# Rewoven instruction orders, one ring of five banks for VectorE, and weights streamed in 8 KB rows

### Which function is being tuned?

```python
h = rmsnorm(x, norm1_g)
q, k, v, u = split(h @ w_in)                     # 512, 128, 128, 512 columns
o_attn = windowed_gqa(q, k, v, sink_logits)      # 8 heads of 64, 2 key heads, window 128, blocks of 128
o_pool = pool_mixer(u, pool_w, pool_scale)       # centred means over 2, 4, 8, 16 tokens, minus the token
gates = sigmoid(h @ w_gate + b_gate)             # 2 x 1024 columns
merged = gates[:, 0] * (o_attn @ w_branch[0]) + gates[:, 1] * (o_pool @ w_branch[1])
x = x + merged @ w_out
h2 = rmsnorm(x, norm2_g)
scores = per head and half: (h2 @ w_query) @ sub_keys.T    # 8 heads, 2 halves, 128 keys
top 16 of each half -> 256 sums -> best 16 of 16384 experts per head, softmax of their sums
x = x + sum over the 128 chosen: gelu(u_e . h2) * gate * v_e
out = rmsnorm(x, norm_final_g)
```

### Which lines change?

- Start: the query columns of the input weights come in two halves, each with its own semaphore. ScalarE does one small square root ahead of the first norm. The input weights lie in another region, so that the first tile's logit inputs and values are loaded inside the first stage, at tile 4, instead of after it.
- Banks: the logits (two banks) and VectorE's other inputs (three banks) share one ring of five. The logit heads alternate between the two key heads; the products with the values alternate between the two output halves.
- Pooling: the three bands of tokens become the own tile and 16 edge rows.
- Streams: gate, output and key weights are laid out so that each half of a slot is one row of 8 KB in each partition (before: pieces of 1 KB).
- Orders: the routes lag one less, and VectorE's loop ends one turn earlier; ScalarE divides before the second key product, and the softmax of experts leaves the middle of the probability copies. The gating of the first four-chunk group stands behind most of the last four routes, and the first eight sums of the expert products behind all of them.
- Scatter: the cells of all dense routes are kept (before: a ring of eight), and GpSimd takes the heads in an order that alternates between tiles.

```diff
@@ -167,13 +168,14 @@
                 return region[:, at[0] - n:at[0]] if dt is F32 else region[:, at[0] - n:at[0]].bitcast(dt)
             return take
 
-        win_sb = region1[:, 0:KC * 1280].rearrange("p (k n) -> p k n", k=KC)
+        win_sb = region2[:, 6144:6144 + KC * 1280].rearrange("p (k n) -> p k n", k=KC)
         wb_sb = region3[:, 0:2 * AC * D].rearrange("p (b k n) -> p b k n", b=2, k=AC)
...
@@ -254,14 +259,28 @@
                     sp.dma_start(ident[:, :], identity).then_inc(const_in, 16)
                     sp.dma_start(gain[:, :], norm1_g.partition_broadcast(P)).then_inc(const_in, 16)
                     for part, (at, n) in enumerate(IN_PARTS):
-                        sp.dma_start(win_sb[:, :, at:at + n], w_in[:, at:at + n].rearrange("(k p) n -> p k n", p=P)
-                                     ).then_inc(win_in[part], 16)
                         if part == 0:
+                            sp.dma_start(win_sb[:, 0:4, at:at + n],
+                                         w_in[0:4 * P, at:at + n].rearrange("(k p) n -> p k n", p=P)
+                                         ).then_inc(win_first, 16)
+                            sp.dma_start(win_sb[:, 4:8, at:at + n],
+                                         w_in[4 * P:8 * P, at:at + n].rearrange("(k p) n -> p k n", p=P)
+                                         ).then_inc(win_in[part], 16)
                             load_fold(0)
+                        else:
+                            sp.dma_start(win_sb[:, :, at:at + n],
+                                         w_in[:, at:at + n].rearrange("(k p) n -> p k n", p=P)
+                                         ).then_inc(win_in[part], 16)
                     for t in range(1, TILES):
                         sp.wait_ge(h_ready, t)
                         sp.dma_start(xin[:, :], x[rows(t), :]).then_inc(x_in, 16)
                         load_fold(t)
+                        if t == TILES - 4:
+                            sp.wait_ge(pads_out, 6 * 16)
+                            for stored in (qT_out, kT_out, v_out, u_out):
+                                sp.wait_ge(stored, 16 * 2)
+                            load_logit_inputs(sp, 0)
+                            load_values(sp, 0)
                         if t == TILES - 3:
...
                             sp.dma_start(pw_sb, pool_w.rearrange("p (g n) -> p g n", g=GROUPS)).then_inc(pool_in, 16)
                             sp.dma_start(ps_sb, pool_scale).then_inc(pool_in, 16)
@@ -270,12 +289,8 @@
                             sp.dma_start(wb_sb[:, b, :, :],
                                          w_branch[b * ATT:(b + 1) * ATT, :].rearrange("(k p) n -> p k n", p=P)
                                          ).then_inc(wb_in, 16)
-                    sp.wait_ge(pads_out, 6 * 16)
                     for stored in (qT_out, kT_out, v_out, u_out):
                         sp.wait_ge(stored, 16 * TILES)
-                    by_dve.filled(sp, TILES - 1, 0)
-                    load_logit_inputs(sp, 0)
...
@@ -338,6 +353,7 @@
                     by_act.open(act)
                     fold.open(act)
                     act.wait_ge(eps_ready, 1)
+                    nc.scalar.activation(small[:, 15:16], small[:, 14:15], ACT.Sqrt)
                     measure(0)
...
@@ -403,9 +419,11 @@
                 def _(pe):
                     def project(t, ring, place, part):
                         at, n = IN_PARTS[part]
-                        pe.wait_ge(win_in[part], 16)
+                        pe.wait_ge(win_first if part == 0 else win_in[part], 16)
                         bank = ring.claim(pe, t, place)
                         for k in range(KC):
+                            if part == 0 and k == 4:
+                                pe.wait_ge(win_in[0], 16)
                             last = nc.tensor.matmul(bank[:, 0:n], hT[:, k, :], win_sb[:, k, at:at + n],
...
@@ -473,12 +491,13 @@
         FIRST = DENSE * CHUNKS
         SPARSE = TILES - DENSE
         STEPS = 24
-        CELLS = 8
+        CELLS = FIRST
+        SCATTER_TILES = (0, 0, 0, 0, 0, 1, 0, 1, 0, 1, 2, 1, 2, 1, 2, 1, 2, 3, 2, 3, 2, 3, 1, 3, 2, 3, 0, 3, 1, 3, 2, 3)
         SWITCH = 3
 
 
         take = carve(region2)
-        stream = [take(KC * BANK).rearrange("p (k n) -> p k n", k=KC) for _ in range(SWITCH)]
+        stream = [take(KC * BANK) for _ in range(SWITCH)]
         h2T_dense_at = take(KC * DT)
...
@@ -519,7 +538,7 @@
                 if 0 <= t < TILES:
                     if kind in ("key", "gate", "out"):
                         stream_order.append((kind, t, c))
-                    if kind in ("gate", "out", "branch"):
+                    if kind in ("gate", "out", "branch", "logit"):
                         bank_order.append((kind, t, c))
                     else:
...
@@ -597,10 +617,10 @@
         x1_ready, h2_ready = sem("x1_ready"), sem("h2_ready")
         sumsq1_ready, rms1_ready, rstd1_ready = (sem(n) for n in ("sumsq1_ready", "rms1_ready", "rstd1_ready"))
         x1_out, h2_out = sem("x1_stored"), sem("h2_stored")
-        logits = Ring(psum[0:2], sem("logits_full"), sem("logits_free"), QH)
-        b_dve = Ring(psum[2:5], sem("b_dve_full"), sem("b_dve_free"), 3)
+        b_dve = Ring(psum[0:5], sem("b_dve_full"), sem("b_dve_free"), 5)
         turns = Ring(psum[5:8], sem("turns_full"), sem("turns_free"), 3)
         EXPS = QH + 1
+        LOGIT_HEADS = (0, 4, 1, 5, 2, 6, 3, 7)
 
...
@@ -684,18 +704,12 @@
                             b_dve.filled(sp, 0, bank_at[kind, t, c])
                     kind, t, c = stream_order[n]
                     to, arrived = stream[n % SWITCH], stream_in[n % SWITCH]
-                    if kind == "key":
-                        for i in range(2):
-                            sp.dma_start(to[:, :, i * 2 * N_KEYS:(i + 1) * 2 * N_KEYS],
-                                         wp_d[rows(2 * c + i), :].rearrange("p (k n) -> p k n", k=KC)
-                                         ).then_inc(arrived, 16)
-                    else:
-                        of = w_gate if kind == "gate" else w_out
-                        for i in range(2):
-                            at = c * BANK + i * BANK // 2
-                            sp.dma_start(to[:, :, i * BANK // 2:(i + 1) * BANK // 2],
-                                         of[:, at:at + BANK // 2].rearrange("(k p) n -> p k n", p=P)
-                                         ).then_inc(arrived, 16)
+                    for i in range(2):
+                        if kind == "key":
+                            of = wp_d[rows(2 * c + i), :]
+                        else:
+                            of = (w_gate if kind == "gate" else w_out)[rows(c), i * 2 * D:(i + 1) * 2 * D]
+                        sp.dma_start(to[:, i * 2 * D:(i + 1) * 2 * D], of).then_inc(arrived, 16)
 
                 def store_residual(t):
...
@@ -801,8 +815,8 @@
             @block.gpsimd
             def _(pool):
                 pool.wait_ge(cleared, 16 * TILES)
-                heads = sorted((t * 4 + hd, t, hd) for t in range(DENSE) for hd in range(PEER_HEADS))
-                for _, t, hd in heads:
+                for place, t in enumerate(SCATTER_TILES):
+                    hd = SCATTER_TILES[:place].count(t)
                     r, s = t * CHUNKS + hd // CH, hd % CH
...
@@ -839,13 +853,13 @@
 
                 def attend(t):
                     pe.wait_ge(qk_in, 32 * t + 32)
-                    for hd in range(QH):
+                    for n, hd in enumerate(LOGIT_HEADS):
                         g, c = divmod(hd, 4)
                         half = slice(g * HEAD_DIM, (g + 1) * HEAD_DIM)
-                        bank = logits.claim(pe, t, hd)
+                        bank = b_dve.claim(pe, 0, bank_at["logit", t, n])
                         nc.tensor.matmul(bank[:, 0:CW], mix_qT[half, c, :],
                                          kw[half, :, :].rearrange("p b n -> p (b n)"), start=True, stop=True
-                                         ).then_inc(logits.full, 1)
+                                         ).then_inc(b_dve.full, 1)
 
                 def turn_probs(t):
...
@@ -857,21 +871,22 @@
                         last.then_inc(turns.full, 1)
 
                 def pool_means(t):
-                    pe.wait_ge(vu_in, 32 * t + 32)
+                    pe.wait_ge(vu_in, 64 * t + 64)
                     pe.wait_ge(band_in, 16 * (1 + (t > 0) + (t == TILES - 1)))
                     bank = turns.claim(pe, 0, turn_at["pool", t, 0])
                     for g in range(GROUPS):
-                        for b in range(3):
-                            last = nc.tensor.matmul(bank[:, g * P:(g + 1) * P], uw[:, b, g * P:(g + 1) * P],
-                                                    band_sb[:, b, g, :], start=(b == 0), stop=(b == 2))
+                        part = slice(g * P, (g + 1) * P)
```

(143 more changed lines are left out.)

12 lines of the change are left out of this document (3 added, 9 removed).

### What does the profiler show before the change?

How to read it: one execution, slowest core, us unless ns; L and a number is a source line. 1 busy time by engine, 2 the same in 40 slices (tenths; PEclk the granted TensorE clock), 3 DMA queues, 4 the chain that set the end, 5 groups by cost and what they waited for, 6 DMA issues and landing times.

```text
span 2952.2 us, 23794 instructions
## 1 busy us (share of the span) xinstructions
PE 2791.4 (95%) x7224; PEld 1301.2 (44%) x7224; DVE 2239.1 (76%) x4371; ACT 548.9 (19%) x1496; POOL 1365.8 (46%) x1083
## 2 busy tenths in 40 slices
PE   6998998989889979899999999999999999999996
PEld 4654444444444434344444444444444444444442
DVE  0002258898988788888888888888888788888888
ACT  2223312212222112111111211111111111111112
POOL 1110006677777765144544454544445454445453
PEclk9998999999999989999999999999999999999998
DMA  8999776856868668499999999999999999999997
GB/s 312 350 382 334 245 248 196 269 171 207 254 194 270 188 229 307 179 402 393 411 419 404 419 415 416 413 397 415 408 418 407 414 416 414 399 412 413 415 401 277
DMA packets 343295, 1006.24 MB, mean 341 GB/s; under 512 B 34880, under 2 KB 207040, under 8 KB 258048
## 3 DMA queue, kind: packets, MB, share of 16 engines
q0 software_dynamic: 94496, 555.81, 46.5%
q1 hardware_dynamic: 232160, 415.35, 39.7%
q10 hardware_dynamic: 16512, 33.55, 2.9%
HBM read 939.61 MB, written 65.01 MB: 340 GB/s over the span
## 4 chain that ended last, share of the span: by engine, by line
PE 46%; POOL 16%; DMA 16%; DVE 12%; issue 9%; ACT 1%; SPq 0%; DVEq 0%; POOLq 0%; ACTq 0%
PE bank L945 17%; PE bank L958 16%; POOL expert_gate_scratch L814 14%; DMA region<-in_peer_uv,chosen 13%; PE bank L409 4%; PE bank L937 3%; DVE region L1395 3%; DVE region L1380 2%; POOL region L829 1%; DVE region L1424 1%; DMA expert_gate_scratch<-region 1%; DMA region<-in_w_in 1%; PE bank L927 1%; PE bank L888 1%; PE bank L908 1%
## 5 line engine op out<-in xcount | busy, mean ns | idle before, releaser
L829 POOL DMA_INDIRECT region<-in_peer_uv,chosen x512 | 826.3, 1614 | 934.9 <-DVE region L1395 786.4
L945 PE MATMUL bank<-region 128*128 128x512 f32 x2048 | 890.0, 595 | 14.1 <-ACT region L1082 13.3
L958 PE MATMUL bank<-region 128*128 128x512 f32 x2048 | 884.4, 592 | 2.9 <-DVE region L1412 2.9
L1380 DVE CUSTOM_DVE_ANT_0 region<-region 128x1024 f32<-128x1024 f32 x512 | 612.2, 1219 | 163.9 <-DMA region<-in_peer_uv,chosen 163.8
L814 POOL DMA_INDIRECT expert_gate_scratch<-region x512 | 509.6, 995 | 436.0 <-DVE region L1346 227.5
L1395 DVE SCALAR_TENSOR_TENSOR region<-region,coef 128x1024 f32<-128x1024 f32 x512 | 655.7, 1281 | 9.2
L945 PEld LDWEIGHTS bank<-region 128*128 128x128 f32 x2048 | 390.4, 191 | 508.7 <-issue 490.4
L958 PEld LDWEIGHTS bank<-region 128*128 128x128 f32 x2048 | 389.0, 190 | 493.0 <-issue 489.0
L1074 ACT ACTIVATE gelu<-dots 128x2 f32<-128x2 f32 x256 | 52.1, 204 | 1325.9 <-DVE dots L1380 1325.8
L937 PE MATMUL bank<-region 128*128 128x512 f32 x512 | 227.7, 598 | 5.3 <-issue 5.3
L927 PE MATMUL bank<-region 128*128 128x512 f32 x512 | 225.8, 595 | 3.1 <-ACT region L1047 3.1
(11 more groups left out here) (137 smaller groups left out, 1748.3 us busy)
## 6 DMA issues: line engine op xcount, KB each, us to landing
region<-in_w_gate SPq DMA_DIRECT2D x64, 1024.0 KB
region<-key_weight_scratch SPq DMA_DIRECT2D x64, 1024.0 KB
region<-in_peer_v SPq DMA_DIRECT2D x64, 1024.0 KB, 10.3
region<-in_peer_u_t SPq DMA_DIRECT2D x64, 1024.0 KB, 14.5
expert_gate_scratch<-region ACTq DMA_DIRECT2D x8, 4096.0 KB, 21.9
region<-in_w_out SPq DMA_DIRECT2D x32, 1024.0 KB
region<-expert_gate_scratch SPq DMA_DIRECT2D x128, 256.0 KB, 14.8
region<-in_bias_table SPq DMA_DIRECT2D x8, 1536.0 KB, 9.3
```

The costliest lines, as they stand in the source:

```text
L829: pool.indirect_dma_start(rows_uv[:, n % RING, :], None, peer_uv[:, :], bass.IndirectOffsetOnAxis(chosen[:, n:n + 1], 0)).then_inc(rows_in ...
L945: last = nc.tensor.matmul(bank[:, 0:DT], u_rows[c % NU][:, k, :], h2T_dense[:, k, :], start=(k == 0), stop=(k == KC - 1))
L958: last = nc.tensor.matmul(bank[:, :], a_rows[c % NA][:, t * P:(t + 1) * P], v_rows[c % NV][:, half * BANK:(half + 1) * BANK], start=(q == ...
L1380: nc.vector.tensor_tensor_reduce(out=row, in0=row, in1=h2_now[s % 2], scale=1.0, scalar=0.0, op0=ALU.mult, op1=ALU.add, accum_out=dots[:, ...
```

### How fast was the old version?

| | |
|---|---|
| median of three executions | 2957.44 us |
| profiled execution, own time | 2953.99 us |
| its span | 2952.2 us |
| TensorE busy | 2791.4 us (95%) |
| VectorE busy | 2239.1 us (76%) |
| GpSimd busy | 1365.8 us (46%) |
| ScalarE busy | 548.9 us (19%) |
| mean granted TensorE clock | 0.976 |

### What happened to the run time?

The edit saved 0.65% of the run time.

The changed kernel takes 2931.3 us (median of five, 2930.24 to 2933.39) against 2952.58 us for the kernel before in the same rounds. The ratio is 0.9935, with a 95% interval of 0.992 to 0.995. It is faster, by 21 us between the medians and by 0.65% in the ratio, so within 2%; 2876 us was forecast, with 2840 to 2925 as the range. One of the five executions of the kernel before took 10125.46 us, which does not move its median. The profiled execution has a span of 2929.5 us against 2952.2.

What follows compares the result with a forecast made beforehand. The prediction held that TensorE, busy 2791 of 2952 us, sets the end, and that only its idle time ahead of 1236 us can be recovered: 2957 − 8 − 10 − 55 − 8 = 2876 us, range 2840 to 2925.

Steps and rivals of the forecast that it cites:

- start: First projections, behind a 31 us landing of the input weights: half the weights now suffice, 8 us off.
- boundary to the second stage: Before the first gate product: bias table and logit inputs load earlier, partly returning as a gate-weight wait; 10 us off.
- the layer loop: TensorE's 83 us idle between 454 and 1148 us: new order and five banks recover 55 us.
- the handover to the experts: Up to 1236 us: VectorE has one route of about 18 us less, but gates first experts later; 8 us off.
- The rival that only the order was bad: From the experiments: the norm's late place sets the turn; moving it saves 45 us or more; no chance given.
- a case of the other side: VectorE's last four routes precede the expert banks' opening: TensorE idles 40 us more, middle yields only 20; 2977 us.
- Rows of 8 KB: Weight streams: 8 KB rows shorten transfers at a DMA share of only 0.71, so they add little.

### Why the forecast had the direction right and the size wrong

The forecast was 2876 us (range 2840 to 2925) and the changed kernel took 2931.3. The forecast took 81 us off in four terms; the traces show 23, the timed runs 21. Behind each term stands what the traces show: start 8 (2), boundary to the second stage 10 (6), the layer loop 55 (25), the handover to the experts 8 (9 in the other direction). The direction came out right, but not by the mechanism that was to bring most of it.

**Main cause: VectorE is the full engine in the layer loop, and the change takes almost no work off it.** The prediction read VectorE (600 us busy of 694) and TensorE (611 of 694) as about equally full, and took the idle time of both as waits for each other, 55 us of which a better order would win back. That is the step that failed. Of the 13 us in which VectorE is not busy in a full turn of 120.4 us (from the logits of one tile to those of the next), the profile names only 5 as waits; the other 8 lie in small gaps between some 320 instructions, and they were still 8 in the changed order. VectorE's real load was about 116 of 120. Two runs show that it sets the turn of the changed kernel, 118.5 us. With half of the key products' contraction taken out, 10 to 13 us of TensorE's work in a turn, the turn stayed at 118.1 to 118.7 us. With the sums over experts chosen twice taken from VectorE (28 us a turn) it fell to 98.9, and the kernel to 0.977 of the kernel before, where the changed kernel is at 0.9935. The rival that only the order was bad is out as well: with the norm 12 steps earlier in VectorE's order the wait of 11.8 us for it shrank to about 3.5, but 8.5 us of waiting for VectorE came up elsewhere, and the full turn gained 2.1 us.

**The named waits of TensorE were the wrong thing to sum.** The prediction took the 28, 24 and 23 us in which TensorE waited for transposed probabilities, merged tiles and branch products as what there was to win. They went almost entirely: with another 5 us behind ScalarE's division, 79.7 us became 5.7. But TensorE's waits in the loop are 83 us again, 56.5 of them for VectorE's norm, and 21.0 for copies on ScalarE that stand behind a wait for VectorE. When another engine sets the pace, waits of this one only tell where it meets it. In the full turns the work that TensorE saved (105.8 to 101.2 us busy) became waiting too.

**What the loop did gain.** From the first gate product to the transposes of the last normed tile the gain is 25 us (7.7 to 32.4 us ahead). The largest part is the turn from the logits of tile 6 to those of tile 7, which fell by 10.6 us (120.4 to 109.8). The routes start one earlier, so VectorE does 69.0 us in the turn of tile 2, where it did 49.5 and idled, and 99.4 instead of 105.5 in that of tile 6, into which one route with the sums over experts chosen twice fewer falls. The turns of tiles 1 and 2 fell by 2.7 us each; TensorE fills them, and its logits alone take 2.8 us less there (6.3 to 3.5). About 2 us come from each of the three full turns. This is read from the traces; neither the routes nor the logits were put back by themselves.

**Start and boundary:** 18 us were forecast and 8 came. The half of the weights on which the first product now waits brought it forward by 3.2 us (16.2 to 13.0), of which 0.8 is VectorE's first norm (11.0 to 10.2), but the later parts of the weights landed hardly sooner: the next wait for them grew from 1.9 to 4.6 us, and the first logits came only 2.1 us earlier. At the boundary the bias table left the chain. What holds the first gate product in both kernels is its weights: the last arrival counted on their semaphore is at 240.2 us before and 232.5 after, 0.1 us ahead of the product (240.3 and 232.6).

**Handover:** 8 us less were forecast and 9 more came. The prediction had named the loss (the last routes precede the opening of the expert banks) as a case of the other side, at 40 us, and left it out of the sum. TensorE waited 13.0 us for VectorE to open the banks of the expert products. With them opened at step 60 of the last 96 route steps the wait was 3.6 us and the second group's products started 12 us earlier, 10 of them from this.

**Rows of 8 KB:** that they would add little was right. With pieces of 1 KB put back and all orders kept, 2935.5 us stand against 2932.7 for the changed kernel in the same rounds, and the turns are the same.

**GpSimd's scatter** was the other engine that could have set the turn before: in a full turn its 92 scatters filled the 120 us (91 busy and 29 in the pauses between them), and the changed kernel leaves it 12 us of waiting for VectorE. But no instruction of VectorE waits for a scatter in the turns of either kernel. What came late by it was only the read-back of the table at the handover: VectorE waited 6.0 us for it before, and none is named after.

The Trainium skill, Perfetto Trace Analysis, section "Identifying the Most-Contended Engine", calls the engine with the highest occupancy the most contended one, and for TensorE puts other measures in place of matmul busy time. By busy time over the span it would be TensorE here (94% against 76% for VectorE). In a full turn of the changed kernel VectorE is ahead (106.6 us busy against 101.2 of 118.0), and the runs agree with this reading by turn. The same page, section "DMA Optimizations", says that transfers under 2 KB have a significant overhead each, and calls larger ones the primary optimization where HBM utilization is high and the DMA binds. The trace agrees on the transfers: the DMA share of a full turn fell from 0.70 to 0.61, and was 0.70 again with the pieces of 1 KB. Here the DMA did not bind.

### What carries over to other kernels?

Before a new order is priced, find the engine whose busy time plus the small gaps between its instructions fills the turn; a new order there is worth little more than the waits that the profile names on it (5 us of 120 here), and the waits of the other engines mostly changed their names. What helped is work taken off that engine; work moved into a turn where it is idle, as the earlier routes did for tile 2, is the likely source of part of the gain. The cheapest test is a pair of runs: take work from one engine, then from the other, and see which of them moves the turn.

### What did the runs show of the hardware?

- Logits whose heads alternate between the two halves of 64 partitions run side by side on TensorE: eight heads took 6.30 us in the kernel before and 3.46 us after, for the same 16 matmul records, which start in pairs within 0.02 us where TensorE had a bank free for both. Behind the waits of the full turns, at a lower granted clock, they took 4.0 to 5.0. One tile before and one after (start us, us, engine, line, operation, count):

```profile
693.30 6.30 PE L846 MATMUL bank<-region 64*128 64x384 f32 x16
```

```profile
271.33 3.46 PE L860 MATMUL bank<-region 64*128 64x384 f32 x16
```

  The Trainium skill, TensorE: Matmul & The Clock Gate, section "Why this matters for your kernels", says that small contractions placed in different row groups run concurrently, and the trace agrees (a factor of 1.8 for two).
- The chain of the kernel before ran through the GpSimd scatter for most of a turn, and in the kernel after it runs through VectorE. Yet the turn hardly changed, from 120.4 to 118.5 us. The chain is followed back from the end and names one engine, here the one whose last scatter ended at 1160.4 us, just ahead of the read-back; VectorE's own work in the turn was as long. The rows that lead, for a turn before and one after, and GpSimd's idle time in the turn before:

```profile
by line: POOL expert_gate_scratch L814 75.4%; issue 25.2%; POOLq L811 0.0%
```

```profile
POOL expert_gate_scratch L814 <- issue: 29.4, 92, 1.6
```

```profile
by line: DVE region L1362 7.7%; DVE again L1365 7.6%; DVE region L1359 7.6%; issue 7.2%; DVE region L1251 6.8%; DVE region L1300 4.4%; DVE found L1305 4.1%; DVE region L1294 4.1%; DVE topi L1249 3.9%; DVE topi L1255 3.9%; PE bank L860 3.2%;
```

- Loads of 1 MB in pieces of 1 KB took longer to issue. Six of them for the first gate weights took 14.3 us to issue in pieces of 1 KB and 3.6 in rows of 8 KB, with the same orders (17.9 in the kernel before). In the full turns, where two are issued at a time, it was 1.0 to 1.2 us before against 0.8 after, and the time of the kernel did not show it. The issues with 1 KB and with 8 KB (start us, us, queue, count):

```profile
223.23 14.26 SPq L717 DMA_DIRECT2D region<-in_w_gate  x6
```

```profile
223.06 3.63 SPq L712 DMA_DIRECT2D region<-in_w_gate  x6
```

- The granted clock of TensorE in a full turn is lower the more TensorE idles in it: 0.94 with 106 us busy of 120 before, 0.92 with 101 of 118 after, 0.86 and 0.87 with 88 to 91 of 118 when its work was cut. With no idle time at all it was 0.98 in one case (98.9 of 98.9 us) and 1.00 in another (97.0 of 97.0, the turn of tile 2). In turns that VectorE sets, TensorE had time left over for it. Behind them it cost something in both kernels: 32 output products behind a wait of 15.0 us took 17.0 us before, where 13.9 is their time at the full clock, and 64 key products behind a wait of 17.0 us took 30.6 after, where 27.7 is that of 64 such products at the full clock.
